# A decoder trunk with expert retrieval: the front reordered, and the u and v rows gathered by separate transfers

## What was changed

The constant DENSE, zero before, goes with all code behind it, which did nothing. In the front: the ring is no longer cleared; the biases of the column parts are added by VectorE where matmuls added them; norm 0 stands ahead of the modulation; the input projection is done chunk by chunk, its weights loaded once into the idle `hrep` and `ring` buffers; chunk 1's projection is laced into the attention of chunk 0; scores are handled four or two heads at once; modulation parts 3 and 4 come after the output projection. In the gathers: u and v are separate tables, and each unit takes two indirect transfers of 4 KB per partition, the u one allowed as soon as VectorE has used the slot's u half.

```diff
+        n = batches(c)                    # HEADS * (c + 1) * P // NT
+        steps = [("score", c, 0), ("score", c, 1)]
+        for j in range(n):
+            steps += [("probT", c, j), ("value", c, j)] + ([("score", c, j + 2)] if j + 2 < n else [])
...
-    order = mods(0, (0, 1)) + normed(0, 0) + normed(1, 0) + [("in", 0), ("in", 1), ("qknorm", 0), ("in", 2), ("in", 3)]
-    order += [("qkT", 0, i) for i in range(2)] + [("pool", 0), ("poolout", 0), ("qknorm", 1)]
-    order += between(attention(0), mods(0, (2, 3, 4)), 2) + [("qkT", 1, i) for i in range(2)]
-    order += projection(0) + [("pool", 1), ("poolout", 1)]
-    order += normed(0, 1) + queries(0, [0]) + between(routing(0, [0]), queries(0, [1]) + replicas(0), 1)
-    order += [("wg", 0, 0)] + routing(0, [1])
+    order = [("norm", 0, 0)] + mods(0, (0, 1)) + normed(0, 0)[1:] + [("in", 0, 0), ("in", 1, 0), ("qknorm", 0)]
+    order += normed(1, 0) + [("in", 2, 0), ("in", 3, 0)] + [("qkT", 0, i) for i in range(2)]
+    order += [("pool", 0), ("poolout", 0)]
+    order += between(attention(0), [("in", i, 1) for i in range(IN_TILES)] + mods(0, (2,)), 1)
+    order += [("qknorm", 1)] + projection(0) + mods(0, (3, 4)) + normed(0, 1)
+    order += queries(0, [0]) + between(routing(0, [0]), queries(0, [1]) + replicas(0), 1) + [("wg", 0, 0)]
+    order += [("qkT", 1, i) for i in range(2)] + [("pool", 1), ("poolout", 1)] + routing(0, [1])
...
+        def w_in_at(n):
+            if n < 4:
+                return hrep[:, n // 2, n % 2 * 2:n % 2 * 2 + 2, :].rearrange("p b d -> p (b d)")
+            return ring[:, n - 4, :]
...
-            nc.gpsimd.memset(ring[:, :, :], 0.0).then_inc(rows_zeroed, 1)
-
             def fetch(n):
                 v, g = divmod(n, GG)
                 if g % HG == 0:
                     wait_read(pool, "relay", v, g // HG)
-                if n == 0:
-                    pool.wait_ge(rows_zeroed, 1)
                 if n < LEAD:
+                    wait_full(pool, "in", IN_TILES - 1, 1)
                     wait_full(pool, "poolout", 1)
                     wait_full(pool, "qkT", 1, 1)
                 else:
-                    wait_summed(pool, n - LEAD)
-                for s in range(GS):
-                    u = GS * n + s
...
-                    nc.gpsimd.indirect_dma_start(
-                        out=ring[:, u % RING, :], out_offset=None, in_=a[f"uv{v // CHUNKS}"],
-                        in_offset=bass.IndirectOffsetOnAxis(ap=ids[:, v % CHUNKS, GS * g + s:GS * g + s + 1], axis=0),
-                        **check,
-                    ).then_inc(row_in[u % RING], 16)
+                    pool.wait_ge(dotted, n - LEAD + 1)
+                for part, landed in enumerate((row_in, value_in)):
+                    if part and n >= LEAD:
+                        wait_summed(pool, n - LEAD)
+                    for s in range(GS):
+                        u = GS * n + s
+                        nc.gpsimd.indirect_dma_start(
+                            out=ring[:, u % RING, part * D:(part + 1) * D], out_offset=None, in_=a[f"{'uv'[part]}{v // CHUNKS}"],
+                            in_offset=bass.IndirectOffsetOnAxis(ap=ids[:, v % CHUNKS, GS * g + s:GS * g + s + 1], axis=0),
+                        ).then_inc(landed[u % RING], 16)
...
                     for j in range(4):
-                        nc.tensor.matmul(bank[:, j:j + 1], modsum[:, i % 2, j * P:(j + 1) * P], ones[:, 0:1],
-                                         start=True, stop=False)
-                        last = nc.tensor.matmul(bank[:, j:j + 1], adab[0:MOD_ROWS, j * P:(j + 1) * P],
-                                                ident[0:MOD_ROWS, n:n + 1], start=False, stop=True)
+                        last = nc.tensor.matmul(bank[:, j:j + 1], modsum[:, i % 2, j * P:(j + 1) * P], ones[:, 0:1],
+                                                start=True, stop=True)
...
                 pe.wait_ge(weighed, n + 1)
+                for u in range(GS * n, GS * n + GS):
+                    pe.wait_ge(value_in[u % RING], 16 * (u // RING + 1))
```

More of the change, by code:

```diff
@@ L55 @@
 COLUMN_PARTS = {0: 0, 1: 1, 3: 2, 4: 3}
[L57 to L60, removed]
+COST = {"modpart": 2.2, "mod": 1.2, "norm": 5.0, "normT": 1.5, "in": 7.0, "out": 7.0, "outread": 1.4, "hrep": 2.0,
+        "query": 3.6, "key": 0.6, "score": 3.0, "probT": 1.0, "value": 1.0, "attout": 1.0, "attT": 1.0, "conv": 10.5,
+        "convread": 2.8, "route": 2.3, "pick": 3.0, "relay": 1.0, "wg": 0.1, "finish": 3.0}
 def trunk(nc, a, out):
@@ L85, in normed, with batches @@
         return [("norm", v, which), ("normT", v, which, 0), ("normT", v, which, 1)]
+    def batches(c):
+        return HEADS * (c + 1) * P // NT
     def attention(c):
[L89 to L93, removed]
+        n = batches(c)
+        steps = [("score", c, 0), ("score", c, 1)]
+        for j in range(n):
+            steps += [("probT", c, j), ("value", c, j)] + ([("score", c, j + 2)] if j + 2 < n else [])
         return steps + [("attout", c), ("attT", c)]
@@ L118, in lookups @@
         return steps
[L120 to L129, removed]
     def replicas(v):
@@ L160, in trunk @@
         lane(replicas(vb), g0 + 50, g0 + 58)
[L161 to L168, removed]
+        end = g0 + 66
         lane([("finish", va)], end, end + 1)
@@ L214, in fills @@
         if name == "in":
-            return [(2 * c_ + w[0] % 2, ("in", w[0], c_)) for c_ in range(CHUNKS)]
+            return [(2 * w[1] + w[0] % 2, stage)]
         if name == "qkT":
@@ L276, in trunk @@
     for key in source:
-        if key[0] in ("modpart", "in", "out", "conv") and key[-1] == 0:
+        if key[0] in ("modpart", "out", "conv") and key[-1] == 0:
             part_nth[key] = len(part_nth)
@@ L324, in trunk @@
         zT = flat_at(3072, 2048, "p (k t) -> p k t", k=KC)
[L325 to L329, removed]
+        sc = flat_at(5120, 1024, "p (b n) -> p b n", b=2)
+        pr = flat_at(6144, 1024, "p (b n) -> p b n", b=2)
+        prT = flat_at(7168, 1024, "p (b k t) -> p b k t", b=2, k=4)
+        otok = keep[:, 8192:8704]
+        bias = keep[:, 8704:9088]
         xt = flat_at(5120, 256, "p (j t) -> p j t", j=2)
@@ L377, in trunk @@
         part_used = sem("part_used")
-        val_used = sem("val_used")
+        win_in = [sem(f"win_in{i}") for i in range(2 * IN_TILES)]
         row_in = [sem(f"row_in{i}") for i in range(RING)]
+        value_in = [sem(f"value_in{i}") for i in range(RING)]
         cols_in = sem("cols_in")
@@ L433, in closes @@
             v, g = divmod(n, GG)
-            return g == GG - 1 and not values_last(v)
+            return g == GG - 1
         def wait_summed(engine, n):
@@ L441, in wait_summed, with batch_nth, batch_heads, heads_in @@
                 engine.wait_ge(summed, n + 1 - sum(closes(m) for m in range(GG - 1, n, GG)))
-        def wait_value(engine, c, h):
-            if h == HEADS - 1:
+        def batch_nth(c, j):
+            return c * batches(0) + j
+        def batch_heads(c, j):
+            per = HEADS // batches(c)
+            first = 2 * per * (j // 2) + j % 2
+            return slice(first, first + 2 * per - 1, 2)
+        def heads_in(c, j):
+            return list(range(HEADS))[batch_heads(c, j)]
+        def wait_value(engine, n):
+            c = int(n >= batches(0))
+            j = n - c * batches(0)
+            if j == batches(c) - 1:
                 wait_full(engine, "pv", c)
             else:
-                engine.wait_ge(pv_done, (HEADS - 1) * c + h + 1)
+                engine.wait_ge(pv_done, n - c + 1)
         def wait_wring(engine, r):
@@ L496, in _ @@
             load(1)
-            sp.dma_start(x[:, :, :], a["x"][0].rearrange("(c p) d -> p c d", p=P)).then_inc(x_in, 16)
             load(2)
-            sp.wait_ge(rows_zeroed, 1)
+            first = 2 * 2 * 2
+            for n in range(2 * IN_TILES):
+                in_load(n)
+                if 3 + n < first:
+                    load(3 + n)
+            sp.dma_start(bias, a["bias"]).then_inc(bias_in, 16)
             sp.dma_start(poolm, a["poolm"]).then_inc(pool_consts, 16)
             sp.dma_start(poolw, a["pool_w"]).then_inc(pool_consts, 16)
-            sp.dma_start(bias, a["bias"]).then_inc(bias_in, 16)
             sp.dma_start(keyT[:, :, :, :], a["keyT"]).then_inc(key_consts, 16)
@@ L505, in _ @@
             sp.dma_start(ident4[:, :], a["ident4"]).then_inc(key_consts, 16)
-            for r in range(3, len(source)):
+            for r in range(first, len(source)):
                 load(r)
@@ L558, in wg_ @@
                                         ALU.mult).then_inc(wg_ready, 1)
[L560 to L569, removed]
-                last.then_inc(hot1_ready, 1)
-            stages = {"gather": gather, "wg": wg_, "hot": hot_}
+            stages = {"gather": gather, "wg": wg_}
             for name, *w in order:
@@ L633, in wait_hT, with in_ @@
                     wait_read(pe, "normT", v, which, b)
-            def in_(i):
```

(177 more changed lines are left out.)

145 lines of the change are left out of this document (41 added, 104 removed).

## The program it belongs to

```python
for layer in range(2):
    sh1, sc1, g1, sh2, sc2, g2 = split(silu(c) @ ada_w[layer] + ada_b[layer], 6)
    h = rms_norm(x, norm_mix_g[layer]) * (1 + sc1) + sh1
    if layer == 0:
        q, k, v, u = split(h @ ab_w_in)                 # 512 columns each
        y = concat(attention(rms_norm(q), rms_norm(k), v), multiscale_pool(u)) @ ab_w_out
    else:
        y = short_gated_conv(h)
    x = x + g1 * y
    h = rms_norm(x, norm_ffn_g[layer]) * (1 + sc2) + sh2
    x = x + g2 * peer_ffn(h)                            # below

def peer_ffn(h):            # per token: 8 heads, 16 experts each, of 16384
    q = h @ w_q
    expert, g = product_key_top16(q, key1, key2)
    act = gelu(einsum('td,thkd->thk', h, u_tab[expert]))
    return einsum('thk,thkd->td', g * act, v_tab[expert])
```

## The kernel as it stood

| | |
|---|---|
| median of the timed runs | 1797.27 us |
| profiled execution, its own time | 1803.77 us |
| profiled execution, span | 1802.0 us |
| PE, DVE, POOL, ACT busy | 1048.4, 1035.6, 627.1, 409.6 us |
| moved by DMA | 676.24 MB, mean 375 GB/s |
| gathers | 512 transfers of 1024 KB, 13.9 us from issue to landing |

### One profiled run, no edit

One profiled execution on the slowest core, in us unless ns is written; L12 is line 12 of the kernel. 1 busy time (PEld: TensorE's weight loads), 2 busy tenths in 40 slices (PEclk: granted clock), 3 DMA queues, 4 the chain that ended last, 5 costly groups with the idle time before them and its releaser, 6 DMA issues.

```text
span 1802.0 us, 19883 instructions
## 1 busy us (share of the span) xinstructions
PE 1048.4 (58%) x7176; PEld 518.3 (29%) x7176; DVE 1035.6 (57%) x2450; ACT 409.6 (23%) x1259; POOL 627.1 (35%) x549
## 2 busy tenths in 40 slices
PE   5799877456644676664654459755664533333333
PEld 3345543234312323442122017533431300000000
DVE  2120365789996324444456665569999645555454
ACT  0221263323323111111122221123333311111111
POOL 3000044433333312334444443223433444444452
PEclk9795878587866655777756569868886755555555
DMA  8255499999998998999999999999998899999997
GB/s 317 70 183 216 140 384 418 421 421 390 418 385 352 421 405 316 402 421 421 422 422 420 421 421 415 420 413 397 409 421 324 343 420 422 421 421 422 421 422 312
DMA packets 94006, 676.24 MB, mean 375 GB/s; under 512 B 10684, under 2 KB 11068, under 8 KB 11988
## 3 DMA queue, kind: packets, MB, share of 16 engines
q0 software_dynamic: 73728, 536.90, 72.3%
q1 hardware_dynamic: 20180, 138.07, 19.4%
HBM read 673.88 MB, written 1.05 MB: 375 GB/s over the span
## 4 chain that ended last, share of the span: by engine, by line
DMA 40%; PE 24%; DVE 21%; issue 6%; POOL 5%; ACT 3%; SPq 0%; ACTq 0%; POOLq 0%; DVEq 0%
DMA t_ring<-in_uv,t_ids 36%; DVE t_ring L1297 8%; POOL t_ring L535 4%; PE p_b L816 3%; DMA t_wring<-in_ada 3%; PE p_t L765 3%; PE p_a L816 2%; PE p_a L751 2%; PE p_a L648 2%; PE p_b L648 2%; PE p_a L732 1%; ACT t_wt L1061 1%; PE p_b L596 1%; DVE t_cand L1239 1%; PE p_b L751 1%
## 5 line engine op out<-in xcount | busy, mean ns | idle before, releaser
L535 POOL DMA_INDIRECT t_ring<-in_uv,t_ids x512 | 577.9, 1129 | 939.4 <-PE p_a L816 477.4
L1297 DVE CUSTOM_DVE_ANT_0 t_ring<-t_ring,t_hrep 128x1024 f32<-128x1024 f32 x512 | 628.3, 1242 | 476.5 <-DMA t_ring<-in_uv,t_ids 470.0
L816 PE MATMUL p_b<-t_ring,t_wt 128*32 128x512 f32 x1024 | 224.8, 971 | 358.7 <-ACT t_wt L1061 358.6
L816 PE MATMUL p_a<-t_ring,t_wt 128*32 128x512 f32 x1024 | 183.8, 801 | 197.8 <-ACT t_wt L1061 197.5
L1055 ACT ACTIVATE t_gel<-t_dots 128x2 f32<-128x2 f32 x256 | 51.9, 203 | 858.1 <-DVE t_dots L1297 844.0
L816 PEld LDWEIGHTS p_b<-t_ring,t_wt 128*32 128x32 f32 x1024 | 25.5, 134 | 535.5 <-ACT t_wt L1061 528.7
L765 PE MATMUL p_t<-t_hT,t_wring 128*128 128x128 f32 x1024 | 147.1, 312 | 10.7 <-DMA t_wring<-in_w_q 6.4
L765 PEld LDWEIGHTS p_t<-t_hT,t_wring 128*128 128x128 f32 x1024 | 142.2, 226 | 38.0 <-issue 28.6
L1061 ACT ACTIVATE t_wt<-t_wg,t_gel 128x32 f32<-128x32 f32 x512 | 136.6, 314 | 25.0 <-PE p_b L816 0.9
L556 POOL TENSOR_TENSOR t_wg<-t_ident,t_gs 128x512 f32<-128x512 f32 x32 | 35.3, 1104 | 211.4 <-ACT t_gs L1039 210.8
L816 PEld LDWEIGHTS p_a<-t_ring,t_wt 128*32 128x32 f32 x1024 | 24.4, 124 | 269.7 <-ACT t_wt L1061 252.6
(11 more groups left out here) (164 smaller groups left out, 1166.7 us busy)
## 6 DMA issues: line engine op xcount, KB each, us to landing
t_wring<-in_ada SPq DMA_DIRECT2D x48, 1024.0 KB, 9.0
t_wring<-in_w_q SPq DMA_DIRECT2D x32, 1024.0 KB, 9.9
t_wring<-in_w_conv SPq DMA_DIRECT2D x24, 1024.0 KB, 10.6
t_wring<-in_w_out SPq DMA_DIRECT2D x16, 1024.0 KB, 9.0
t_wring<-in_w_in SPq DMA_DIRECT2D x8, 1024.0 KB, 5.9
t_ring<-in_uv,t_ids POOLq DMA_INDIRECT x512, 13.9
t_x<-in_x SPq DMA_DIRECT2D x1, 1024.0 KB, 9.2
out_x<-t_x SPq DMA_DIRECT2D x2, 512.0 KB, 5.2
```

What stands on the lines that cost most here:

```text
L535: nc.gpsimd.indirect_dma_start(out=ring[:, u % RING, :], out_offset=None, in_=a[f"uv{v // CHUNKS}"], in_offset=bass.IndirectOffsetOnAxis(a ...
L816: last = nc.tensor.matmul(bank[BLK * b:BLK * b + BLK, :], wt[:, n % 2, s, :], ring[:, u % RING, D + half * NT:D + (half + 1) * NT], start= ...
L1297: last = nc.vector.tensor_tensor_reduce(out=ring[:, u % RING, 0:D], in0=ring[:, u % RING, 0:D], in1=hrep[:, v % CHUNKS, u % QUAD, :], scal ...
```

## Measured

New time over old: 1.030, so slower.

The changed kernel took 1852.65 us (median of four runs, 1835.18 to 1860.64) beside 1796.92 us for the kernel before: the ratio is 1.030, with a 95% interval of 1.025 to 1.035. It is slower. The profiled execution took 1853.35 us, with a span of 1851.4 us.

A forecast was written before the change was run, and what follows sets the result against it. TensorE was taken to bound mostly up to the first gather, the DMA engines after it. A front 36 us earlier and gathers 60 us later made about 24 us slower: 1821 us, range 1770 to 1865.

The forecast's parts named there:

- GpSimd's time binds the last steps and costs 35 us there: Last 78 pairs of units: GpSimd needs about 5.4 us a pair where the DMA needs 4.9; 35 us later.
- The steps beside weight loads lose 25 us to the completions of more transfers: The 178 pairs before: GpSimd has room, but each 4 KB transfer costs the DMA engines its own completion; estimated 25 us.
- The front starts the gathers 36 us earlier: Before the first gather: ring clearing 6, bias matmuls 14, input projection by chunk 8, batched attention and moved modulation tiles 8 us.
- The modulation tiles that I counted as hidden beside the next norm: Front: modulation tiles moved beside the next norm, together with batched attention, were to save 8 us.
- the clearing of the ring: Front: it takes 13.76 us on the chain, but weights loaded beside it, so its removal was counted as 6 us.
- the bias matmuls: Front: 0.51 us for each group, four to a tile, eight tiles before the first gather; removal saves some 14 us.
- the net: Whole kernel: front 36 us earlier, gather phase 60 us later, so about 24 us slower.

## Looking back

### Why the prediction missed

The main cause of the measured loss is that gathering u and v by separate transfers doubles what GpSimd has to issue, from 512 to 1,024 indirect transfers. An issue of 128 rows takes 0.94 us and a pause of 0.30 us, whatever it brings. In the last 79 gather steps, which have no weight loads beside them, the four issues of a step, some of them longer than 0.94 us, and their pauses need 5.58 us, where the DMA engines moved the same bytes in 5.05 us: 42 us of the 49 us between the two traces. With the split alone the kernel took 1847.0 us beside 1794.62; with the rewritten front alone 1792.25. With a memset of 1.28 us behind each of the old 512 issues, and nothing else changed, the last steps took 5.57 us and the kernel 1863.92 us.

Point by point:

- *GpSimd's time binds the last steps and costs 35 us there.* Right, and near in size: 42 us. The forecast's own figures, 5.4 us against 4.9 over 78 steps, make 39 us and not 35. Measured were 5.58 against 5.05 us over 79 steps; the mean issue was 1.03 us from 1450 to 1830 us, and GpSimd had only 7 us of waiting for slots left in these 380.
- *The steps beside weight loads lose 25 us to the completions of more transfers.* Too much: 9.6 us (11.7 with the split alone). Their rate fell from about 421 to 411 GB/s. With the memset in place of the split, slices of 421 and 422 remain, so the fall belongs to the split; whether to the completions, to the packets of 4 KB or to the number of transfers no run shows. With the new front and the old gathers these steps took 1142.1 us where they had taken 1150.2, a gain that the forecast did not have.
- *The front starts the gathers 36 us earlier.* This is the step that failed, by some 40 us. The first gather was issued at 231.3 us against 226.5. In other executions it came at 219.1, 219.6 and 222.5 us with the old front and at 224.8 and 231.0 us with the new one, so this moment moves by some 7 us and the new front isn't ahead. At the output projection it looked far ahead: it began at 149.25 us, 31 us earlier than the old one's 180.25. But the four modulation tiles of parts 3 and 4, and chunk 1's transposes, which the old front had done by then, were still to come. At the norm behind the projection 5.4 us were left (192.12 against 197.48), and at the first gather nothing. Two placements did that.
  - The modulation tiles that I counted as hidden beside the next norm (with batched attention, 8 us) were in series with it. The norm on VectorE stands behind their last step in the list, so it started at 192.12 us, 26 us behind the output projection; before, 1.6 us. Some 12.7 us of that is waiting for weights. A better order on VectorE could have hidden at most the 5.7 us of the norm itself, since ScalarE's scaling of its transposes needs what the tiles make. With the modulation tiles moved in among chunk 1's input projection, and the gathers as before, the kernel took 1780.57 us against 1791.39: 10.8 us back. The norm started at 173.92 us, 23.6 us ahead of the old front, and the first gather was issued at 213.3 us, 13.2 us ahead. So even then the front gave far less than 36 us.
  - Chunk 1's transposes and pooling stand behind all of the `hrep` work in TensorE's program, and the first gather waits for them: from the first query matmul to the first gather it took 30.5 us, from 200.82 to 231.3, and 20.2 us before. These 10 us are read from the traces alone; no run moved these stages.
  - Two smaller terms, the clearing of the ring and the bias matmuls, gave nothing like their 6 and half of 14 us at the start: the first modulation tiles ended at 45.8 us where they had ended at 46.9. TensorE waited 10.4 and 12.8 us for modulation weights there, with the input projection's weights loaded between them.
- *The end.* Not in the sum: the last transfer lands in 5.9 us and not in 14.2, and from the first issue of the last step to the end of the span it took 7.1 us less.

The direction was forecast right, but the net was 24 us where 55.7 were measured. The forecast of 1821 us was thus low by 32 us: 41 from the front and 7 from the last steps, less 15 from the middle steps and 7 from the end, which makes 26 of span; the remaining 6 are that the traced execution of the kernel before was slower than its median.

### What to carry to other kernels

Before a transfer is split, count the issues of the engine that makes them per period of the bound: here 4 x 1.24 us filled a period of 5.05 us even at their shortest, and the slower issues broke it. Look for the stretch where the DMA engines have nothing but the gathers to do, for there lay 42 us of the loss. A stage moved "beside" another can hide no more than the other's length when the step behind both needs both, and nothing where an engine's own program order puts it first: check the data, the order on the engine that runs the next critical instruction, and whether the weight slots let its loads come early. And when a reordered front looks ahead at one point, list what it still has to do there that the old one had done.

### What the runs showed of the hardware that I had not expected

- A DMA share of 1.00 with 385 GB/s, and of 0.99 with 391 GB/s, where 1.01 went with 421 GB/s: here the busy share of the DMA engines did not tell whether they were the bound. What changed were the time from issue to landing (13.5 us before, 6.4 with half the bytes, 7.3 with the memset and the bytes as before) and GpSimd's waits for slots (173 us before, 7 and 2.4 us).
- Gathers of 64 rows, alternately to the lower and the upper half of the partitions, ran at 252 GB/s in the last stretch, against 421 for 128 rows, with as many bytes and the packet size the same. Both halves read the same table rows, which was not separated from the 64 partitions.
- The issue of an indirect transfer took 0.90 us for 64 rows of 8 KB, 0.94 us for 128 rows of 8 KB and 0.94 us for 128 rows of 4 KB.
- The same 32 matmuls of the output projection, in two executions of one and the same kernel (the new front with the old gathers), took 13.9 and 16.8 us. From 120 to 160 us the granted clock was 1.00 in the first (the 2.4 GHz level all the time) and 0.79 in the second, a mix of both levels. The first gather came at 224.8 and 231.0 us. So a single trace says when a front ends only to within 6 or 7 us, and the 13.9 us of the run with the modulation tiles moved need not come from their place. What made the clock differ between the two executions stays open.
